# Three-product matmuls that stream their columns in descending order, in a one-core two-block model

## The chip, the cores and the metric

The kernel runs on one core of one Trainium2 chip. The metric is device time in microseconds (us), from the start to the end of one execution; the figure given is a median of several executions. Less is better.

## What is computed

Two model blocks over 512 tokens of width 2048, in float32. The first projects the tokens, runs an RWKV-7 branch and an HGRN-2 branch over them, projects back and normalizes. The second is a latent-attention layer (16 heads) followed by a differential-attention layer (8 heads), each with input projections, scores, softmax, values, a gate and an output projection.

```python
proj = jnp.einsum('btd,dc->btc', h, w_in[l])                 # first block: input projections
y = jnp.einsum('btc,cd->btd', concat([o_rwkv, o_hgrn]), w_out[l])
h = _layer_norm(ALPHA * h + y, ln_w[l], ln_b[l])
...
z = rms_norm(x, norm_g) @ w_in                               # second block, both layers
sc = jnp.einsum('bhqd,bhkd->bhqk', qi, k_t) * scale          # attention scores
...
return x + (o * jax.nn.silu(gate)) @ w_out
```

## The kernel before

Everything is kept transposed: 128 model columns on the partitions, the 512 tokens along the free dimension. A tile is 128 output columns by 512 tokens and is built in one PSUM bank (`proj0` to `proj3`) from 16 blocks of 128 input columns; the latent projections use 4 blocks.

A float32 product is made from parts. Weights and activations are each split into a high part in the type `fp32r` and the rest (`w_hi` and `w_lo`, `x_hi` and `x_lo`). One block of a tile is then three matmuls into the same bank: high by high, high by low, low by high. The helper `multiply` (L346) issues these three: L348, L349 and L350 of the profile. In each, the weight block of 128 by 128 is the stationary operand, loaded by a weight load of its own, and the activation block of 128 by 512 is the moving operand, which streams past it column by column, while the 512 sums are written or added to the 512 float32 columns of the bank.

`multiply` is called from five places: `project` (L352; the input projections of all stages), `out_half` (L1131; the three output projections and the gates), `mla_project` (the latent projections), and the score products of the two attention layers (`mla_heads_pe` and `diff_heads_pe`, into the `work` banks). Two kinds of `fp32r` matmul of the same shape stand outside it: L2176 and L2177, which add the rotary part to the latent attention's scores, and nine in `out_last_blocks` (L1167, L1170). All other matmuls (transposes, sums over rows, the recurrences) are plain float32.

The order of the TensorE instructions is written out by hand: each stage interleaves the products of the next tiles with the small matmuls of the heads in progress, so that TensorE has products to do while VectorE and ScalarE work. GpSimd (POOL) splits the weights (L320, L324) as the DMA queue of SyncE brings them in; four weight slots turn round. VectorE and ScalarE take finished tiles out of the banks. Semaphores tie the engines: `w_split` counts split weights, `w_used` finished products, `tile_free` banks taken.

For the recurrent stage `hgrn_mix_dve` already uses operands in descending order elsewhere, on ScalarE and VectorE: `straight_and_back` (L1249) gives two views of a row of four blocks, the blocks 0 and 2 in ascending order and the blocks 1 and 3 in descending order. L1339, L1427, L1450 and L1485 run once with each.

Of the kernel before, what the change touches and what calls it, by code (L numbers as in the profile page):

```python
# [205 lines left out]
def build(nc, io):  # L206
    stack = ExitStack()
    with stack:
# [136 lines left out]

        def multiply(pe, out, w_h, w_l, a_h, a_l, start, stop):  # L346

            pe.matmul(out, w_h, a_h, start=start, stop=False)  # L348
            pe.matmul(out, w_h, a_l, start=False, stop=False)  # L349
            return pe.matmul(out, w_l, a_h, start=False, stop=stop)  # L350

        def project(pe, unit, tile, bank, slot=0):  # L352

            for h in range(2):
                if h == 0 and not (isinstance(tile, int) and tile < 4):
                    pe.wait_ge(tile_free, tile - 3)
                s = (slot + h) % SLOTS
                for k in range(UNIT_KB):
                    b = h * UNIT_KB + k
                    if k % PIECE_KB == 0:  # L360
                        pe.wait_ge(w_split, PIECES * (unit + h) + k // PIECE_KB + 1)
                    mm = multiply(pe, proj[bank][:, :], hi_v[:, s, k], lo_v[:, s, k], xh[b], xl[b],
                                  b == 0, b == KB - 1)
                    if k == UNIT_KB - 1:
                        mm.then_inc(w_used, 1)
                    yield
# [764 lines left out]
        def out_half(pe, st_, i, j, h, ks=range(UNIT_KB)):  # L1131

            unit, tile = st_.unit + 8 * i + 4 * h + j, st_.tile + 4 * i + j
            if h == 0:
                pe.wait_ge(tile_free, tile - 3)
            s = (st_.unit + j) % SLOTS
            for k in ks:
                b = h * UNIT_KB + k
                if k % PIECE_KB == 0 or k == ks[0]:
                    pe.wait_ge(w_split, PIECES * unit + k // PIECE_KB + 1)  # L1140
                if b < st_.by_pool:
                    pe.wait_ge(pool_lo, b + 1)
                else:
                    pe.wait_ge(st_.lo.sem, st_.lo.done(f"lo{b}"))
                mm = multiply(pe, proj[j % 4][:, :], hi_v[:, s, k], lo_v[:, s, k],
                              st_.o_hi[b], st_.o_lo[b], b == 0, b == KB - 1)
                if k == UNIT_KB - 1:
                    mm.then_inc(w_used, 1)
                yield
# [925 lines left out]
        def mla_project(pe, i):  # L2075

            unit, tile = U_MLA + 4 * i, T_MLA + 7 * i
            for j in range(7):
                pe.wait_ge(w_split, PIECES * (unit + UNIT_OF[j] + 1))

                pe.wait_ge(tile_free, tile + (j - 2 if j < 3 else j - 3))
                s = (U_MLA + UNIT_OF[j]) % SLOTS
                for n, k in enumerate(BLOCKS_OF[j]):
                    b = LAT_OF[j] + n
                    mm = multiply(pe, proj[MLA_BANK(j)][:, :], hi_v[:, s, k], lo_v[:, s, k], lat_hi[:, b], lat_lo[:, b],
                                  n == 0, n == LB - 1)
                    if n == LB - 1:
                        mm.then_inc(mla_tile if j in (0, 3, 4) else w_used, 1)
                    yield
# [888 lines left out]
```

## Time and profile before

| | |
|---|---|
| median of 3 runs | 3097.61 us (3096.4 to 3098.13) |
| the profiled execution | 3098.78 us |
| its span, first to last instruction | 3096.9 us |
| TensorE (PE) busy | 3058.1 us, 99% of the span |
| weight loads (PEld), beside PE | 2481.5 us |
| VectorE (DVE) / ScalarE (ACT) / GpSimd (POOL) busy | 1533.8 / 802.7 / 2075.4 us |
| mean granted TensorE clock | 0.998 of full speed |

A profile row of a matmul shows its start and a modelled end that lies behind the start of the next one, since matmuls are pipelined. So the duration in a row (0.39 us for 128x512) is not what the matmul costs in a row of others; that is the distance from one start to the next.

### The profile page before, as it was taken

How to read it: one execution, taken by the hardware profiler on the slowest of the kernel's cores; microseconds unless marked ns; L12 is line 12 of the kernel's file. 1: busy time of each engine (PE TensorE's matmuls, PEld its weight loads, DVE VectorE, ACT ScalarE, POOL GpSimd, SP SyncE). 2: the span in 40 equal slices, each digit the busy share in tenths (PEclk: the TensorE clock that was granted, in tenths of full speed). 3: DMA queues.
4: the chain of work that ended last, by engine and by line, in shares of the span. 5: the costliest groups of instructions: out<-in, count | busy, mean ns of one | idle time of the engine just before them, and what ended most of it. 6: DMA issues, size and time to landing. Idle time of an engine off the chain costs nothing.

```text
span 3096.9 us, 60223 instructions
## 1 busy us (share of the span) xinstructions
PE 3058.1 (99%) x19614; PEld 2481.5 (80%) x19614; DVE 1533.8 (50%) x2996; ACT 802.7 (26%) x1552; POOL 2075.4 (67%) x3468
## 2 busy tenths in 40 slices
PE   8999999999999999999999999999999999999999
PEld 6777777788888788788778778888888888888787
DVE  5566555566576755711566673144244324423600
ACT  2333333233232203200355552021112112211300
POOL 7555555578788696987733456887666766776575
PEclk9999999999999999999999999999999999999999
DMA  5222122132222232333211112332222222222142
GB/s 162 63 63 63 58 61 63 57 92 82 76 82 79 75 94 79 83 96 95 76 41 34 47 41 79 97 94 81 84 79 68 88 75 77 79 81 81 55 129 88
DMA packets 461253, 239.61 MB, mean 77 GB/s; under 512 B 27917, under 2 KB 456392, under 8 KB 461128
## 3 DMA queue, kind: packets, MB, share of 16 engines
q1 hardware_dynamic: 457148, 232.14, 25.8%
q10 hardware_dynamic: 3980, 5.63, 0.5%
q8 instruction: 99, 1.62, 0.2%
q14 instruction: 26, 0.21, 0.0%
HBM read 233.52 MB, written 4.19 MB: 77 GB/s over the span
## 4 chain that ended last, share of the span: by engine, by line
PE 91%; DVE 5%; issue 1%; ACT 1%; DMA 0%; POOL 0%; SPq 0%; DVEq 0%; ACTq 0%; PEldq 0%; POOLq 0%
PE proj L348 25%; PE proj L350 24%; PE proj L349 24%; PE work L2613 2%; PE work L2195 2%; PE work L2188 1%; PE work L348 1%; PE work L349 1%; PE work L350 1%; PE work L729 1%; PE work L743 1%; PE work L1307 1%; PE work L1560 1%; PE work L1546 1%; DVE lat_sq L1850 0%
## 5 line engine op out<-in xcount | busy, mean ns | idle before, releaser
L320 POOL TENSOR_SCALAR w_hi<-raw_weights 128x256 fp32r<-128x256 f32 x1728 | 784.0, 462 | 987.9 <-DMA raw_weights<-w_in 340.4
L324 POOL TENSOR_TENSOR w_lo<-raw_weights,w_hi 128x256 fp32r<-128x256 f32 x1728 | 1354.3, 794 | 0.0
L348 PE MATMUL proj<-x_hi,w_hi 128*128 128x512 f32 x2976 | 1209.0, 406 | 6.6 <-DVE x_lo L1838 4.2
L350 PE MATMUL proj<-x_hi,w_lo 128*128 128x512 f32 x2976 | 1171.2, 394 | 0.0
L349 PE MATMUL proj<-x_lo,w_hi 128*128 128x512 f32 x2976 | 1164.5, 391 | 0.0
L348 PEld LDWEIGHTS proj<-x_hi,w_hi 128*128 128x128 f32 x2976 | 560.2, 188 | 138.7 <-POOL w_lo L324 12.8
L350 PEld LDWEIGHTS proj<-x_hi,w_lo 128*128 128x128 f32 x2976 | 559.8, 188 | 125.1
L349 PEld LDWEIGHTS proj<-x_lo,w_hi 128*128 128x128 f32 x2976 | 560.8, 188 | 111.9 <-issue 2.2
L348 PE MATMUL proj<-o_hi,w_hi 128*128 128x512 f32 x253 | 100.4, 397 | 1.2 <-POOL w_lo L324 0.6
L350 PE MATMUL proj<-o_hi,w_lo 128*128 128x512 f32 x253 | 99.7, 394 | 0.0
L349 PE MATMUL proj<-o_lo,w_hi 128*128 128x512 f32 x253 | 99.1, 392 | 0.0
L348 PE MATMUL proj<-lat_hi,w_hi 128*128 128x512 f32 x224 | 93.4, 417 | 2.3 <-DVE mla_q L2282 2.0
L2749 DVE TENSOR_TENSOR diff_v<-proj,diff_rinv_all 128x512 f32<-128x512 f32 x16 | 11.1, 692 | 164.7 <-PE proj L350 164.7
L2678 ACT ACTIVATE diff_exp<-diff_scores,diff_rows,diff_small 128x512 f32<-128x512 f32 x64 | 52.2, 816 | 145.5 <-DVE diff_rows L2810 145.5
L350 PE MATMUL proj<-lat_hi,w_lo 128*128 128x512 f32 x224 | 88.4, 394 | 0.0
L349 PE MATMUL proj<-lat_lo,w_hi 128*128 128x512 f32 x224 | 87.8, 392 | 0.0
L2249 ACT ACTIVATE mla_exp<-mla_scores,mla_rows,mla_small 128x512 f32<-128x512 f32 x64 | 52.1, 815 | 106.8 <-DVE mla_rows L2348 106.8
L2390 DVE TENSOR_TENSOR y_group<-mix,proj 128x512 f32<-128x512 f32 x16 | 11.0, 688 | 136.4 <-PE proj L350 136.4
L2195 PE MATMUL work<-gate_tanh,mla_v_tok 128*128 128x128 f32 x512 | 67.6, 275 | 0.0
L2613 PEld LDWEIGHTS work<-diff_probs_keys,diff_v_tok 128*128 128x128 f32 x512 | 62.2, 192 | 2.7
L2195 PEld LDWEIGHTS work<-gate_tanh,mla_v_tok 128*128 128x128 f32 x512 | 62.8, 192 | 0.7
L2613 PE MATMUL work<-diff_probs_keys,diff_v_tok 128*128 128x128 f32 x512 | 62.4, 275 | 0.0
(497 smaller groups left out, 3928.8 us busy)
## 6 DMA issues: line engine op xcount, KB each, us to landing
raw_weights<-w_in SPq DMA_DIRECT2D x260, 256.0 KB, 3.1
raw_weights<-b_w_in SPq DMA_DIRECT2D x256, 256.0 KB, 3.1
raw_weights<-a_w_in SPq DMA_DIRECT2D x100, 256.0 KB, 3.2
raw_weights<-w_out SPq DMA_DIRECT2D x64, 256.0 KB, 2.9
raw_weights<-a_w_out SPq DMA_DIRECT2D x64, 256.0 KB, 2.9
raw_weights<-b_w_out SPq DMA_DIRECT2D x64, 256.0 KB, 3.0
raw_weights<-a_w_kv_up SPq DMA_DIRECT2D x32, 256.0 KB, 2.8
mix<-x SPq DMA_DIRECT2D x4, 1024.0 KB, 8.8
```

The lines of the kernel that those rows point to most:

```text
L320: pool.tensor_scalar(part(hi_v, s, q), part(raw_v, s, q), 1.0, 1.0, ALU.mult, ALU.mult).then_inc(hi_done, 1)
L324: pool.tensor_tensor(part(lo_v, s, q - 1), part(raw_v, s, q - 1), part(hi_v, s, q - 1).bitcast(F32), ALU.subtract).then_inc(w_split, 1)
L348: pe.matmul(out, w_h, a_h, start=start, stop=False)
L349: pe.matmul(out, w_h, a_l, start=False, stop=False)
L350: return pe.matmul(out, w_l, a_h, start=False, stop=stop)
L729: mm = pe.matmul(work[Y_BANKS[q]][HEADS[h ^ 1 ^ q], c64(c)], nb[hs, n, 0], tri[hs, c64(n)], start=True, stop=True)
L743: mm = pe.matmul(work[X_BANKS[q]][hs, c32(c)], y_m[at, c64(NC_H * q + c)], odd if q else tri_over[at, c32(c)], start=True, stop=True)
L1307: mm = pe.matmul(work[2 + n % 2][:, gs], ke[n % 2][:, gs], qe[n % 2][:, gs], start=True, stop=True)
L2195: mm = pe.matmul(work[2 + k % 2][:, 0:P], m_vt[h][:, cs], m_pt[k % 2][:, cs], start=(c == 0), stop=(c == TB - 1))
L2249: act.activation(m_e[k % 2][:, :], m_sc[k % 2][:, :], ACT.Exp, bias=m_row[:, 2 + k % 2:3 + k % 2], scale=m_small[:, k:k + 1], accum_out=m_ ...
L2613: mm = pe.matmul(work[3][:, x * P:(x + 1) * P], d_vt[:, 256 * c + x * P:256 * c + (x + 1) * P], d_pt[:, c * P:(c + 1) * P], start=(c == 0) ...
L2678: act.activation(d_e[c][:, :], d_sc[c][:, :], ACT.Exp, bias=d_row[:, 2 + c:3 + c], scale=d_small[:, 4 * c + k:4 * c + k + 1], accum_out=d_ ...
```

## The change

`multiply` turns the column order of three of its operands around before it issues the three matmuls: the bank and both parts of the moving operand. The stationary operands stay. Column 511 of the activations goes in first and its sums go to column 511 of the bank, then 510, and so on to column 0. Each sum lands where it did, so the engines that read the bank afterwards are unchanged. No instruction is added or removed, and no wait.

```diff
         def multiply(pe, out, w_h, w_l, a_h, a_l, start, stop):
 
+            out, a_h, a_l = out[:, ::-1], a_h[:, ::-1], a_l[:, ::-1]
             pe.matmul(out, w_h, a_h, start=start, stop=False)
             pe.matmul(out, w_h, a_l, start=False, stop=False)
             return pe.matmul(out, w_l, a_h, start=False, stop=stop)
```

## Rows read from the trace of the kernel before

**Rows 1.** Page, parts 1 and 2: span, engines, busy tenths and clock.

```profile
span 3096.9 us, 60223 instructions
PE 3058.1 (99%) x19614; PEld 2481.5 (80%) x19614; DVE 1533.8 (50%) x2996; ACT 802.7 (26%) x1552; POOL 2075.4 (67%) x3468
...
PE   8999999999999999999999999999999999999999
...
PEclk9999999999999999999999999999999999999999
```

**Rows 2.** Page, part 4: the chain that ended last, shares of the span.

```profile
PE 91%; DVE 5%; issue 1%; ACT 1%; DMA 0%; POOL 0%; SPq 0%; DVEq 0%; ACTq 0%; PEldq 0%; POOLq 0%
PE proj L348 25%; PE proj L350 24%; PE proj L349 24%; PE work L2613 2%; PE work L2195 2%; PE work L2188 1%; PE work L348 1%; PE work L349 1%; PE work L350 1%; PE work L729 1%; PE work L743 1%; PE work L1307 1%; PE work L1560 1%; PE work L1546 1%; DVE lat_sq L1850 0%
```

**Rows 3.** Busy time by window, whole span: L348, L349, L350 alone, one row each.

```profile
0.00:3097.00 3097.00, 1457.08 (x3581) 674.12 (x3581) 1.00 0.27 77
0.00:3097.00 3097.00, 1401.73 (x3581) 674.83 (x3581) 1.00 0.27 77
0.00:3097.00 3097.00, 1409.36 (x3581) 673.40 (x3581) 1.00 0.27 77
```

**Rows 4.** Timeline of PE (start, duration, instruction): 15 products back to back.

```profile
2299.68 0.39 PE L349 MATMUL proj<-x_lo,w_hi 128*128 128x512 f32 x1
2299.91 0.39 PE L350 MATMUL proj<-x_hi,w_lo 128*128 128x512 f32 x1
...
2302.89 0.39 PE L348 MATMUL proj<-x_hi,w_hi 128*128 128x512 f32 x1
```

**Rows 5.** Timeline of PE: seven products back to back in another stretch.

```profile
1263.70 0.63 PE L349 MATMUL proj<-x_lo,w_hi 128*128 128x512 f32 x1
...
1266.26 0.63 PE L349 MATMUL proj<-x_lo,w_hi 128*128 128x512 f32 x1
```

**Rows 6.** Windows (PE, PEld, DVE, ACT, POOL busy; PEclk; DMA; GB/s): four stretches.

```profile
1263.70:1266.20 2.50, 2.50 (x7) 1.99 (x6) 1.64 (x10) 0.00 (x0) 2.17 (x5) 0.50 0.13 38
1280.00:1320.00 40.00, 40.00 (x177) 32.81 (x176) 23.94 (x32) 6.36 (x8) 39.56 (x61) 1.00 0.34 92
2250.00:2500.00 250.00, 250.00 (x1254) 208.04 (x1253) 101.88 (x206) 50.28 (x102) 165.11 (x291) 1.00 0.26 76
2299.70:2302.80 3.10, 3.10 (x15) 2.56 (x14) 0.00 (x0) 0.00 (x0) 2.07 (x5) 1.00 0.35 105
```

**Rows 7.** Lines run ascending and descending (ns min/median/max, first and last start).

```profile
L1339 ACT ACTIVATE hy<-proj x16: 378/381/385, 637.1 to 1008.9; 128x256 f32<-128x256 f32 x16
...
L1427 DVE TENSOR_TENSOR hg_tmp<-hg_tmp,hy x16: 418/424/849, 642.7 to 1012.2; 128x256 f32<-128x256 f32 x16
...
L1485 DVE TENSOR_TENSOR k_level<-hg_tmp,work x112: 272/275/281, 656.6 to 1046.6; 128x128 f32<-128x128 f32 x112
```

**Rows 8.** Timeline of ACT: one pair of L1339, ascending then descending.

```profile
637.15 0.66 ACT L1339 ACTIVATE hy<-proj 128x256 f32<-128x256 f32 x2 [3.92 <-PE proj L350]
```

**Rows 9.** Line L743 (ns min/median/max): moving operand in one run, and broken.

```profile
L743 PE MATMUL work<-rw_tri_over,rw_tri_y x640: 211/219/240, 93.2 to 602.1; 64*64 64x32 f32 x160
L743 PE MATMUL work<-rw_tri_t,rw_tri_y x640: 219/219/240, 93.2 to 602.1; 64*64 64x32 f32 x160
```

**Rows 10.** Timeline of PE: one score block of the latent attention.

```profile
1535.27 0.40 PE L348 MATMUL work<-mla_sq_part 128*128 128x512 f32 x1
1535.50 0.39 PE L349 MATMUL work<-mla_k_part,mla_sq_part 128*128 128x512 f32 x1
1535.73 0.40 PE L350 MATMUL work<-mla_sq_part,mla_q_part 128*128 128x512 f32 x1
1535.96 0.39 PE L2176 MATMUL work<-mla_k_rope_hi,mla_sq_part 128*128 128x512 f32 x1
1536.19 0.39 PE L2177 MATMUL work<-mla_k_rope_lo,mla_sq_part 128*128 128x512 f32 x1
1536.42 0.40 PE L348 MATMUL proj<-lat_hi,w_hi 128*128 128x512 f32 x1
```

## The prediction

> **What bounds the kernel now.** I read the engine totals first. TensorE is busy for 3058.1 of 3096.9 us, in every fortieth of the span at 80% or more, at the full granted clock [rows 1]. What is left is 38.8 us of idle time on TensorE. The chain of waits says the same: 91% of it lies on TensorE, and the three lines of `multiply` alone carry 73% into the `proj` banks and 3% into the `work` banks [rows 2]. So this kernel is a queue of matmuls, and its time is their number by the distance between their starts.
>
> Then I looked for that number and that distance. The three lines have 3581 matmuls each, 10743 together [rows 3]. In a stretch that has nothing but products, 15 starts lie between 2299.68 and 2302.89, so 14 steps take 3.21 us: 0.2293 us per product [rows 4], at the full clock [rows 6]. By that, 10743 products take 2463 us, 80% of the span. The stretch from 2250 to 2500 shows how little slack there is: TensorE is busy for 250.00 of 250 us [rows 6]. Whatever a product gains or loses in its step, the whole kernel gains or loses 10743 times; 10 ns are 107 us, or 3.5%. That is why an edit with no new instruction deserves a sum at all.
>
> What one step consists of can be read from a second stretch. At half the clock (0.50 granted, so 1.2 GHz [rows 6]), seven products start between 1263.70 and 1266.26: six steps in 2.56 us, 0.4267 us each [rows 5]. If the streaming of 512 columns were all of it, the full clock of 2.4 GHz would halve that to 0.2133 us. The step there is 0.2293 us, so at most 0.0160 us of it is something else than streaming, and 0.2133 us is 512 columns at 2.4 columns per ns.
>
> **The change part by part.** Three access patterns of each product are turned. The number of matmuls, weight loads, waits and semaphore steps is the same, so nothing moves in any queue, and no engine waits for something new. ScalarE and VectorE read a bank only after the last product of a tile, and its sums stand where they stood; they notice nothing. Weight loads read the stationary operand, which is not turned. Adding into a bank needs no price of its own: column c of one product is touched one full step after column c of the one before, in ascending and in descending order alike. At the borders (L2176 and L2177 still ascend into a bank that three descending products have just filled [rows 10]; nine products at the start of an output stage do likewise) the distance for one end of the bank is shorter, at 128 + 9 places of 10743. I put these at nothing.
>
> So the sum has one open term: may a product's 512 columns be read from SBUF, and written to PSUM, backwards at the same 2.4 columns per ns? No row of TensorE shows a descending operand, so I bound it from both sides.
>
> The lower end is nothing. ScalarE's L1339 copies 256 columns twice, first into ascending and then into descending places of SBUF: all 16 take 378 to 385 ns [rows 7], and the second of a pair starts 0.66 - 0.38 = 0.28 us behind the first [rows 8]. VectorE's L1427 writes SBUF and its L1485 reads PSUM in both directions, with 424 and 275 ns for the middle one, and L1485 from 272 to 281 over 112 instructions [rows 7] (half of the 16 runs of L1427 descend, and its median lies 6 ns above its minimum, so the 849 is an exception and not the descending half). So neither memory charges for the direction as such. But the pace is what limits this evidence: 256 columns in 0.28 us is 0.9 columns per ns, and TensorE needs 2.4. A path that moves two neighbouring columns at a time in ascending order and one at a time in descending order would look free from ScalarE and VectorE.
>
> The upper end is therefore a stream at half speed. The row for 1.2 columns per ns is the slow stretch: 0.4267 us per product [rows 5], or 0.1974 us more, times 10743: 2121 us. If the 0.0160 us that don't stream come on top, the step is 0.2293 + 0.2133 = 0.4426 us, and the sum 2292 us.
>
> I take nothing. Both ends rest on rows of this kernel, but the first rests on the two memories themselves read and written backwards, and neighbours remain neighbours: column 511 and 510 are next to each other in memory, exactly as 0 and 1 are. A path that works on pairs of columns gets the same pairs, since 512 is even and the row is walked from its end. A gain is left to the rivals: streaming can't get faster than one column per clock, so only the 0.0160 us of each step could shrink, and I see nothing in them that belongs to the order of columns.
>
> Here a rule of the Trainium skill speaks against the change. On TensorE the trace has only ascending writes, one column behind the other, at 0.2293 us per product [rows 4]. The page "PSUM — Partial Sum Buffer", section "Specifications (TRN2)", gives PSUM lines of 8 bytes, two float32 values, and says that any non-contiguous access pattern slows matmuls significantly; "Advanced Engine Details and Errata", section "PSUM Cachelines", adds that every two consecutive elements should be contiguous. By these the question is whether a step of minus one counts as contiguous, which neither page says and no row here shows. If it does, the sum stays at nothing; if it does not, the half-speed case below holds.
>
> **The rivals.**
> (a) Half speed, on the side of SBUF or of PSUM: the address path joins two columns only when the second lies behind the first. For it: TensorE streams 2.4 columns per ns [rows 4], 2.6 times what the engines with descending rows do [rows 8], so such joining may well be what feeds it. Against it: the two columns of a pair are still neighbours. It decides at the first product, since nothing hides it: TensorE is full [rows 6]. Time: 3098.8 + 2121 = 5220 us, up to 3098.8 + 2292 = 5391 us with the rest on top; it could swallow at most the 38.8 us in which TensorE now waits [rows 1], so 5181 us at the least. The waits would be gone and GpSimd, now 67% busy, would be at some 40%.
> (b) A price at the start of each product, to set up a pattern that isn't the plain one. The nearest row is L743, with the same shape once over one run of 32 columns and once over a broken run: medians of 219 and 219 ns, minima of 211 and 219 [rows 9]. So at most 8 ns, by 10743: 86 us, 3185 us.
> (c) Faster: the 0.0160 us beyond streaming shrink because the last column of one product and the first of the next meet otherwise. All of it would be 172 us: 2927 us. GpSimd would stand in the way in places, as from 1280 to 1320, where it is busy for 39.56 of 40 us [rows 6]. I know of no row that speaks for it.
> (d) The change does not do what it says: since output and moving operand are turned together, whoever lowers the instruction could turn both back. The time would be that of before, and the trace would be the same.
>
> **How the numbers follow.** No change through equal streaming 0.50, and (d) 0.05, both at the time of before; (a) 0.31; (b) 0.09; (c) 0.05. The profiled execution stands at 3098.78 us, 1.2 us above the median of the runs; with a sum of nothing the forecast is that median, 3097.6 us. A measurement of this kernel can tell some 0.2% from no change, which is 6.2 us, so the likeliest case's own range is 3091 to 3104 us. Without (a), three in ten cases would be left out, so the range reaches over (b) and (a) to its upper end, 3091 to 5395 us; only (c) is left out. Faster by over 0.2%: 0.05, from (c). Within 0.2%: 0.55. Slower by over 0.2%: 0.40, from (a) and (b).
>
> **What the profile afterwards would show.** If I am right, 14 steps of products at the full clock again take 3.2 us, TensorE is busy for 99% of some 3097 us, and each of the three lines has 3581 matmuls of unchanged duration. The score blocks hold their own comparison: L348 to L350 descend, L2176 and L2177 right behind them ascend, with the same shape and type [rows 10]. Under (a) the first three would be 0.43 us or more apart and the last two still 0.23 us, with the granted clock at full speed; under (b) the difference would be some ns and the same for every product; under (c) below 0.2293 us. If L2176 and L2177 slow down too, the order of the addition into a bank has a price that I put at nothing. The forecast falls if the step of a product, away from waits, changes by more than half a nanosecond (6 us over 10743).

## The result and the profile after

The changed kernel takes 3138.4 us (median of 4, 3136.72 to 3140.32) beside 3097.86 us for the kernel before. The ratio is 1.0131, with an interval from 1.0115 to 1.0147: slower by 40.5 us, or 1.3%.

The page of the kernel after, parts 1, 2 and 4 (it answers to [rows 1, 2]; the lines of the code are one further down):

```profile
span 3136.2 us, 60223 instructions
PE 3097.2 (99%) x19614; PEld 2481.8 (79%) x19614; DVE 1518.2 (48%) x2996; ACT 802.8 (26%) x1552; POOL 2058.9 (66%) x3468
...
PEclk9999999999999999999999999999999999999999
...
PE 92%; DVE 5%; issue 1%; ACT 1%; DMA 0%; DVEq 0%; SPq 0%; ACTq 0%; PEldq 0%
```

The span has grown by 39.3 us and TensorE's busy time by 39.1 us, from 3058.1 to 3097.2. Its idle time is 39.0 us, beside 38.8 before. The same 19614 matmuls ran, the granted clock is the same, and the busy time of the weight loads moved by 0.3 us. So nothing new is waited for: the matmuls themselves come at a slower pace.

Busy time by window, whole span, for L349, L350 and L351 alone (L348, L349 and L350 of before, [rows 3]; columns: window, length, PE busy, weight loads, clock, DMA share, GB/s):

```profile
0.00:3137.00 3137.00, 1473.01 (x3581) 674.75 (x3581) 1.00 0.26 76
0.00:3137.00 3137.00, 1422.70 (x3581) 675.40 (x3581) 1.00 0.26 76
0.00:3137.00 3137.00, 1422.66 (x3581) 673.80 (x3581) 1.00 0.26 76
```

Counts are equal, and each of the three lines is longer, by 13 to 21 us; the rows overlap, so what counts is the distance between starts. The best place to measure it is the end of the last stage, where 168 products run back to back in every full-length kernel of this study. The last 164 of them are used. Timeline of PE, first and last of these 164, kernel before:

```profile
3050.47 0.39 PE L349 MATMUL proj<-x_lo,w_hi 128*128 128x512 f32 x1
...
3087.77 0.40 PE L350 MATMUL proj<-x_hi,w_lo 128*128 128x512 f32 x1
```

The same, kernel after:

```profile
3088.92 0.40 PE L350 MATMUL proj<-x_lo,w_hi 128*128 128x512 f32 x1
...
3126.96 0.40 PE L351 MATMUL proj<-x_hi,w_lo 128*128 128x512 f32 x1
```

Before, 163 steps take 37.30 us, 228.8 ns each; after, 38.04 us, 233.4 ns each. That is 4.5 ns for a product in a long row. The whole difference, 40.5 us over 10743 products, is 3.8 ns: in rows of 4 to 12 products between small matmuls the rise is only 2.7 ns per product.

At half the clock nothing has changed. Timeline of PE and the window, kernel after, where [rows 5, 6] had six steps in 2.56 us at a clock of 0.50:

```profile
1259.60 0.63 PE L351 MATMUL proj<-x_hi,w_lo 128*128 128x512 f32 x1
...
1262.16 0.63 PE L351 MATMUL proj<-x_hi,w_lo 128*128 128x512 f32 x1
```

```profile
1259.60:1262.20 2.60, 2.60 (x8) 2.02 (x7) 2.60 (x1) 0.00 (x0) 2.60 (x5) 0.50 0.16 45
```

Again six steps in 2.56 us. So in these rows the price exists at 2.4 GHz and not at 1.2 GHz. That points to a limit which doesn't slow down with TensorE's clock; no run shows where it lies.

### The profile page after: what moved, and what is told of

The parts are those of the page before. It is cut to its first block, busy times and chain, and to the rows that moved or that the text cites. A ratio compares the mean times of both kernels' runs of the same rounds, so it can differ in the third digit from the quotient of the medians.

```text
span 3136.2 us, 60223 instructions
## 1 busy us (share of the span) xinstructions
PE 3097.2 (99%) x19614; PEld 2481.8 (79%) x19614; DVE 1518.2 (48%) x2996; ACT 802.8 (26%) x1552; POOL 2058.9 (66%) x3468
## 4 chain that ended last, share of the span: by engine, by line
PE 92%; DVE 5%; issue 1%; ACT 1%; DMA 0%; DVEq 0%; SPq 0%; ACTq 0%; PEldq 0%
PE proj L349 25%; PE proj L350 24%; PE proj L351 24%; PE work L2614 2%; PE work L2196 2%; PE work L2189 1%; PE work L349 1%; PE work L350 1%; PE work L351 1%; PE work L730 1%; PE work L744 1%; PE work L1308 1%; PE work L1561 1%; PE work L1547 1%; DVE lat_sq L1851 0%
## 5 line engine op out<-in xcount | busy, mean ns | idle before, releaser
L349 PE MATMUL proj<-x_hi,w_hi 128*128 128x512 f32 x2976 | 1221.9, 411 | 5.7 <-DVE x_lo L1839 3.8
L350 PE MATMUL proj<-x_lo,w_hi 128*128 128x512 f32 x2976 | 1182.2, 397 | 0.0
L351 PE MATMUL proj<-x_hi,w_lo 128*128 128x512 f32 x2976 | 1182.1, 397 | 0.0
L349 PEld LDWEIGHTS proj<-x_hi,w_hi 128*128 128x128 f32 x2976 | 560.5, 188 | 150.0 <-issue 13.8
L351 PEld LDWEIGHTS proj<-x_hi,w_lo 128*128 128x128 f32 x2976 | 559.9, 188 | 135.4
L350 PEld LDWEIGHTS proj<-x_lo,w_hi 128*128 128x128 f32 x2976 | 561.1, 189 | 118.8 <-issue 2.2
L349 PE MATMUL proj<-o_hi,w_hi 128*128 128x512 f32 x253 | 102.1, 404 | 0.0
L350 PE MATMUL proj<-o_lo,w_hi 128*128 128x512 f32 x253 | 100.7, 398 | 0.0
L351 PE MATMUL proj<-o_hi,w_lo 128*128 128x512 f32 x253 | 100.6, 398 | 0.0
L349 PE MATMUL proj<-lat_hi,w_hi 128*128 128x512 f32 x224 | 94.0, 420 | 2.3 <-DVE mla_q L2283 2.0
L351 PE MATMUL proj<-lat_hi,w_lo 128*128 128x512 f32 x224 | 89.0, 397 | 0.0
L350 PE MATMUL proj<-lat_lo,w_hi 128*128 128x512 f32 x224 | 88.9, 397 | 0.0
```

## The experiments

Each kernel is the kernel before with `multiply` changed as shown. "Step" is the distance between starts in the last 164 products, worked out as above, unless another place is named.

**Read or write.** One of the two turned, the other plain.

```diff
+            a_h, a_l = a_h[:, ::-1], a_l[:, ::-1]
```

> Only the moving operand is read backwards; PSUM is written in ascending order, so every projected tile and score block holds its columns in reverse: a part of the computation is changed. Seen so far: with both turned, the step between products at the full clock grows from 229.4 to 233.4 ns (4.0 ns, 43 us over 10743 products), while at half the clock it is 426.7 ns in both kernels. Theory R (the backward read costs the 4.0 ns): step 233.4 ns, time 3138 us. Theory W (the backward write costs it): step 229.4 ns, time 3098 us. Theory P (the pairing of both orders counts, one alone is worse): step above 233.4 ns, more than 3138 us.

```diff
+            out = out[:, ::-1]
```

> Only PSUM is written backwards; the moving operand is read in ascending order, so tiles and score blocks again hold their columns in reverse. Theory R: step 229.4 ns, 3098 us. Theory W: step 233.4 ns, 3138 us. Theory P: above 233.4 ns. If read and write each cost a part, the two steps of this run and of the one with the read alone lie between 229.4 and 233.4 and their rises add up to 4.0 ns.

The read alone: 3137.53 us, ratio 1.0126 (1.0109 to 1.0143). The write alone: 3097.87 us, ratio 1.0001 (0.9992 to 1.0011). Timeline of PE, the last 164 products, the read backwards:

```profile
3090.47 0.40 PE L350 MATMUL proj<-x_lo,w_hi 128*128 128x512 f32 x1
...
3128.50 0.40 PE L351 MATMUL proj<-x_hi,w_lo 128*128 128x512 f32 x1
```

The same, the write backwards:

```profile
3053.06 0.39 PE L350 MATMUL proj<-x_lo,w_hi 128*128 128x512 f32 x1
...
3090.37 0.40 PE L351 MATMUL proj<-x_hi,w_lo 128*128 128x512 f32 x1
```

38.03 us against 37.31 us: steps of 233.3 and 228.9 ns. The whole price is in the read of the moving operand from SBUF; PSUM takes its columns in descending order for nothing. Theory R stands, W and P fall.

**What of the read.** Other orders, for read and write alike, so each sum lands where it belongs.

```diff
+            out, a_h, a_l = (v.rearrange("p (h c) -> p h c", h=2)[:, ::-1, :] for v in (out, a_h, a_l))
```

> Both operands in two ascending runs, columns 256 to 511 first and 0 to 255 after: not one plain run, but ascending inside it. Theory S (a price at the start for any pattern that isn't one plain run from column 0): step 233.4 ns, 3138 us. Theory B (only going backwards from one column to the next costs): step 229.4 ns, 3098 us; with one jump back of 512 columns in it, at most some tenths of a ns more.

Two ascending runs, the upper first: 3097.96 us, ratio 1.0000 (0.9991 to 1.0010), step 228.8 ns. A pattern that is not one plain run costs nothing by itself.

```diff
+            out, a_h, a_l = (v.rearrange("p (c h) -> p c h", h=2)[:, ::-1, :] for v in (out, a_h, a_l))
```

> The read alone carries the price (233.4 against 229.4 ns per product, 0.4267 us at half the clock either way); what it is in the read is open. Here 256 pairs of columns from the last to the first, ascending inside each pair, for read and write. Theory F (a late first column: the stream starts at the end of the row): 233.4 ns, 3138 us. Theory L (going backwards from group to group costs a little each time, 4.0 ns over the row): 233.4 ns, 3138 us. Theory I (order inside a pair of neighbours): 229.4 ns, 3098 us.

```diff
+            out, a_h, a_l = (v.rearrange("p (c h) -> p c h", h=2)[:, :, ::-1] for v in (out, a_h, a_l))
```

> Pairs of columns from the first to the last, but backwards inside each pair (1, 0, 3, 2, and so on), for read and write. Theory I: 233.4 ns, 3138 us. Theory L: 229.4 ns, 3098 us, since the row is walked upwards. Theory F: 229.4 ns if what counts is the end of the row at which the stream starts, 3098 us.

```diff
+            out, a_h, a_l = (v.rearrange("p (c h) -> p c h", h=4)[:, :, ::-1] for v in (out, a_h, a_l))
```

> Groups of four columns (16 bytes) from the first to the last, backwards inside each group. Theory I in a wider sense (order inside 16 bytes, which pairs alone might not show): 233.4 ns, 3138 us. Theories L and F (the direction in which the row is walked, the end at which it starts): 229.4 ns, 3098 us.

Pairs from the last to the first: 3136.67 us, ratio 1.0131 (1.0111 to 1.0151), step 233.3 ns. Backwards inside pairs: 3098.39 us, 0.9997 (0.9987 to 1.0008). Backwards inside fours: 3096.42 us, 0.9998 (0.9988 to 1.0008). Both have a step of 228.8 ns. So the order inside 16 bytes is free; walking the row from high to low addresses costs, with pairs as with single columns. Timeline of PE, the last 164 products, the pairs from last to first:

```profile
3088.90 0.40 PE L350 MATMUL proj<-x_lo,w_hi 128*128 128x512 f32 x1
...
3126.93 0.40 PE L351 MATMUL proj<-x_hi,w_lo 128*128 128x512 f32 x1
```

And backwards inside fours:

```profile
3050.07 0.39 PE L350 MATMUL proj<-x_lo,w_hi 128*128 128x512 f32 x1
...
3087.37 0.40 PE L351 MATMUL proj<-x_hi,w_lo 128*128 128x512 f32 x1
```

```diff
+            out, a_h, a_l = (v.rearrange("p (h c) -> p h c", h=2)[:, :, ::-1] for v in (out, a_h, a_l))
```

> Two runs, columns 255 to 0 and then 511 to 256, both backwards. Theory L (each backward step a little): 233.4 ns, 3138 us, as with one run. Theory F with a price for every start of a backward run: 237.4 ns, 3179 us; with a price for the first column of an instruction alone: 233.4 ns. Theory I is not told apart from L here.

Two backward runs: 3136.0 us, ratio 1.0129 (1.0109 to 1.0149), step 233.4 ns, as with one. No price per run, and none for starting at the row's end, since these runs start at columns 255 and 511.

**Mixed directions.**

```diff
-            pe.matmul(out, w_h, a_h, start=start, stop=False)
+            back = lambda v: v[:, ::-1]
+            pe.matmul(back(out), w_h, back(a_h), start=start, stop=False)
             pe.matmul(out, w_h, a_l, start=False, stop=False)
-            return pe.matmul(out, w_l, a_h, start=False, stop=stop)
+            return pe.matmul(back(out), w_l, back(a_h), start=False, stop=stop)
```

> The first and third product of each block backwards, the second ascending, so at two of three borders the order turns round. If each backward product pays for itself (R or W): two thirds of the price, mean step 232.1 ns, 3125 us. Theory M (what counts is where the last column of one product and the first of the next lie): two of three borders now meet at the same end of the bank, so the mean step falls below 229.4 ns or rises above 233.4 ns, 3098 us or less, or 3145 us or more.

3125.57 us, ratio 1.0093 (1.0076 to 1.0110): two thirds of the price in time, as by theory R. Product by product it isn't so neat: in the last 164 products the step is 233 to 234 ns behind each of the three, the ascending one too, with a mean of 233.3 ns where theory R gave 232.1:

```profile
3073.72 0.40 PE L350 MATMUL proj<-x_lo,w_hi 128*128 128x512 f32 x1
...
3111.75 0.40 PE L351 MATMUL proj<-x_hi,w_lo 128*128 128x512 f32 x1
```

So in a long row a product's step depends on its neighbour as well, and theory R's sum by products is met in time only. Theory M's own figures didn't come.

**Larger groups.**

```diff
+            out, a_h, a_l = (v.rearrange("p (c h) -> p c h", h=16)[:, :, ::-1] for v in (out, a_h, a_l))
```

> 32 groups of 16 columns (64 bytes) from the first to the last, backwards inside each group, all 512 columns, read and write. Going backwards inside 16 bytes was free. If each step back from one 16 bytes to the 16 before costs (theory L, fine), three of four do: 232.4 ns, 3127 us. If reads are fetched in 64 bytes or more (theory L, coarse), and for theory F: 229.4 ns, 3098 us.

```diff
+            out, a_h, a_l = (v.rearrange("p (c h) -> p c h", h=16)[:, ::-1, :] for v in (out, a_h, a_l))
```

> The counterpart: 32 groups of 16 columns from the last to the first, ascending inside each. Theory L, fine: one of four steps from 16 bytes to the next goes back, 230.4 ns, 3109 us. Theory L, coarse, and theory F: 233.4 ns, 3138 us.

Backwards inside groups of 64 bytes: 3468.3 us, ratio 1.1192 (1.1170 to 1.1214). Groups of 64 bytes from last to first: 3173.59 us, ratio 1.0241 (1.0221 to 1.0261). Neither theory gave these. Timeline of PE, last 164 products, backwards inside the groups:

```profile
3414.20 0.43 PE L350 MATMUL proj<-x_lo,w_hi 128*128 128x512 f32 x1
...
3457.66 0.43 PE L351 MATMUL proj<-x_hi,w_lo 128*128 128x512 f32 x1
```

And the groups from last to first:

```profile
3124.60 0.40 PE L350 MATMUL proj<-x_lo,w_hi 128*128 128x512 f32 x1
...
3163.35 0.40 PE L351 MATMUL proj<-x_hi,w_lo 128*128 128x512 f32 x1
```

Steps of 266.6 and 237.7 ns. A row of 512 columns has 32 such groups. With each group backwards, the walk steps back by 16 bytes three times and then ahead over seven: 37.8 ns over 32 groups, 1.2 ns per group. With the groups from last to first, it is 8.9 ns over the plain step, 0.3 ns per group. So the price is not one of "backward" as such: rows walked upwards group by group can cost more than the row walked downwards throughout. The nearest reading is that it counts whether the next 16 bytes are the ones ahead, and how far off they are. It is argued, not shown: groups between 16 and 64 bytes were not tried, and in both runs read and write are turned together, so how much of 37.8 and 8.9 ns is the read's is open. The write alone was tried only with the whole row turned.

**Does it grow with the columns?** First, products of two lengths in turn: the second and third of a block with 256 columns.

```diff
+            part = lambda v: v[:, 0:256]
             pe.matmul(out, w_h, a_h, start=start, stop=False)
-            pe.matmul(out, w_h, a_l, start=False, stop=False)
-            return pe.matmul(out, w_l, a_h, start=False, stop=stop)
+            pe.matmul(part(out), w_h, part(a_l), start=False, stop=False)
+            return pe.matmul(part(out), w_l, part(a_h), start=False, stop=stop)
```

> The second and third product of each block take only columns 0 to 255 (the first is whole), ascending: the low parts of columns 256 to 511 are left out of every projection and score. It is the base for the next run, for the step behind the second and third product. If streaming bounds the step, it is 229.4 less 256 columns at 2.4 per ns: about 123 ns; if the weight load and its handover do (188 ns from a matmul's start), it stays above 188 ns. GpSimd's 2075 us of weight splitting then bounds the whole kernel: some 2200 to 2500 us.

The same with `part = lambda v: v[:, 0:256][:, ::-1]`:

> The same with the 256 columns of the second and third product backwards, for read and write. Theory L (a little for each step backwards): the step behind such a product grows by 2.0 ns against the run with 256 plain columns. Theory F (a price per instruction, whatever its length): by 4.0 ns. Theory H (the price is hidden as soon as the stream isn't what ends last, as at half the clock): by 0.

2737.08 and 2719.2 us in one execution each, above the 2200 to 2500 us expected. The mean step behind the second product is 120.9 ns plain and 119.7 ns backwards (3581 each), near the figure for streaming; where the full clock was granted it is 118.1 and 117.2 ns (3469 and 3481). So there is no price here. That fits neither L nor F; it is the nothing of theory H. The lengths were then measured by themselves, with all products but those of a tile's first block shortened (`SEQ if start else 384`, then 256):

```diff
+            out, a_h, a_l = (v[:, 0:SEQ if start else 384] for v in (out, a_h, a_l))
```

> All products but those of a tile's first block take columns 0 to 383 only, ascending: the last 128 tokens get the first block alone. Base for the next run. In long rows of products the step is 228.9 ns with 512 columns and was 118 to 119 between two products of 256; a line through these gives 173 to 174 ns here.

> The same with all products backwards. In long rows, 512 columns cost 233.3 against 228.9 ns, 4.45 ns more. Theory L (in proportion to columns): 3.3 ns more than the run with 384 plain columns. Theory F (per instruction): 4.4 ns more. Theory C (collision with the weight load, which reads for about as long whatever the stream's length): some other difference, of either sign, as with 256 columns, where it was 0 to -2.5 ns per product.

> As with 384 columns, but 256: all products but those of a tile's first block take columns 0 to 255 only, ascending. From 228.88 ns at 512 and 173.38 at 384 columns in long rows, 0.4336 ns per column and 6.9 ns beside them: 117.9 ns here.

> The same backwards. Theory L (in proportion; 233.33 at 512 and 176.68 at 384 columns give 0.4426 ns per column and 6.7 beside them): 120.0 ns, 2.1 more than plain. Theory F: 4.4 more. If the weight loads, which need about 107 ns of reading each, set the step at this length: no difference.

Timeline of PE, a long row of each, 384 columns plain (115 starts):

```profile
2659.12 0.34 PE L349 MATMUL proj<-x_hi,w_hi 128*128 128x384 f32 x1
...
2678.88 0.39 PE L349 MATMUL proj<-x_hi,w_hi 128*128 128x512 f32 x1
```

384 columns backwards (115 starts):

```profile
2648.86 0.34 PE L349 MATMUL proj<-x_hi,w_hi 128*128 128x384 f32 x1
...
2669.00 0.40 PE L349 MATMUL proj<-x_hi,w_hi 128*128 128x512 f32 x1
```

256 columns plain, a row of the faster kind (43 starts):

```profile
1877.12 0.28 PE L349 MATMUL proj<-x_hi,w_hi 128*128 128x256 f32 x1
...
1881.88 0.39 PE L349 MATMUL proj<-x_hi,w_hi 128*128 128x512 f32 x1
```

256 columns plain, a row of the more frequent kind (42 starts):

```profile
1974.56 0.28 PE L350 MATMUL proj<-x_lo,w_hi 128*128 128x256 f32 x1
...
1979.39 0.40 PE L349 MATMUL proj<-x_hi,w_hi 128*128 128x512 f32 x1
```

256 columns backwards (43 starts):

```profile
2060.07 0.28 PE L349 MATMUL proj<-x_hi,w_hi 128*128 128x256 f32 x1
...
2065.11 0.40 PE L349 MATMUL proj<-x_hi,w_hi 128*128 128x512 f32 x1
```

384 columns: 173.3 and 176.7 ns. 256 columns: 113.3 or 117.8 ns plain and 120.0 ns backwards. Of the rows of at least 12 products, 33 stand at 113.3, 62 at 117.8 and one at 118.2 ns in plain order, while backwards 99 of 100 stand at 120.0 and one at 119.5 ns. The backward steps of 120.0, 176.7 and 233.3 ns lie on one line: 0.4427 ns per column and 6.7 ns beside it, where 2.4 columns per ns would be 0.4167. So backwards the stream itself is slower, in proportion to its columns. The two rates differ by a sixteenth, as if the backward stream lost one column's time in every 16 columns, which are 64 bytes; why 16, no run shows. Theory F falls: 4.4 ns more than plain would have been 177.7 ns at 384 columns. Theory L holds: 120.0 ns was its figure before the run, though its rise of 2.1 ns is met only against the rows at 117.8 ns; against those at 113.3 ns the rise is 6.7 ns. Theory H does not hold in these rows. The plain order has no such line: its 256 columns stand either at 2.4 columns per ns with the same 6.7 ns beside it (256/2.4 + 6.7 = 113.4) or 4.5 ns above that. The times of these four (2761.08, 2752.43, 2706.96 and 2697.47 us, one execution each) say nothing of the price: with the shorter products TensorE is no longer full (busy for 82% of the span with 256 plain columns), and other engines set part of the time.

**The weight load as the other reader.** The weight load of the next product reads SBUF while this product streams. Here it reads one column 128 times:

```diff
+            w_h, w_l = (v[:, 0:1].to_broadcast([P, P]) for v in (w_h, w_l))
```

> The stationary operand of every product is its first column read 128 times (step 0), so every output column of a tile is the same: a part of the computation is changed, its amount is not. The weight load then stays on one place in SBUF. All columns ascending. Theory C: the 228.9 ns of a step contain collisions with the weight load, so the step falls, at the most to the 213.3 ns of pure streaming. Theories L and F: 228.9 ns as before.

The same, with read and write turned as in the change:

> The same with read and write backwards. Theory C: the price of going backwards against the run with one weight column is gone or differs clearly from 4.45 ns. Theories L and F: 4.45 ns more than that run, 233.3 ns if that run stands at 228.9.

3114.78 and 3137.04 us, one execution each. Timeline of PE, last 164 products, plain:

```profile
3066.05 0.39 PE L350 MATMUL proj<-x_lo,w_hi 128*128 128x512 f32 x1
...
3103.81 0.40 PE L351 MATMUL proj<-x_hi,w_lo 128*128 128x512 f32 x1
```

And backwards:

```profile
3088.00 0.40 PE L351 MATMUL proj<-x_lo,w_hi 128*128 128x512 f32 x1
...
3126.03 0.40 PE L352 MATMUL proj<-x_hi,w_lo 128*128 128x512 f32 x1
```

231.7 ns plain, 233.3 ns backwards: the price falls from 4.5 to 1.7 ns, and it is the plain order that got slower, against theory C's own figure of a fall. So in these rows the pattern of the weight load's read acts on the plain stream's step, and not on that of the backward one. That the two reads collide is the nearest explanation; it is not shown, since no run takes the weight load away.

## Why the prediction was wrong

The forecast was no change, 3097.6 us; the kernel became slower by 1.3%. Its 3138.4 us lie inside the stated range of 3091 to 5395 us, but that is luck: rivals (a) and (b) had made the range so wide, and neither was the cause. The forecast's own sign of being wrong, a step changed by more than half a nanosecond, came with 4.5 ns.

**What held.** The kernel's time is the number of products by their step: 10743 of them, no new wait, the idle time equal, all of the loss in TensorE's busy time. The remark that 10 ns would be 107 us was the right scale: 3.8 ns made 40.5 us. Turning the operands added no instruction and nothing was turned back on the way, so rival (d) falls.

**The step that failed** is the choice of the lower end for the one open term, the price of a product's 512 columns read and written backwards. It measured 4.5 ns per product in a long row and 3.8 ns over all, 40.5 us in sum, and all of it is in the read from SBUF. I took nothing because neighbours stay neighbours: a path that moves pairs of columns gets the same pairs. That much is true (backwards inside pairs and inside fours is free, and so is the write), but it wasn't the right question. The order in which the groups of 16 bytes themselves are read counts, and there I had no row. The evidence for nothing was ScalarE's and VectorE's descending rows, at 0.9 columns per ns, and I had said myself what they can't show. They also make neither access of the change, which reads SBUF and writes PSUM backwards: L1339 and L1427 write SBUF backwards, and L1485 reads PSUM backwards. Of the four lines of that kind, the one that reads SBUF backwards I did not use, L1450 of the kernel before:

```profile
L1450 DVE TENSOR_TENSOR hg_tmp<-hg_tmp,hg_tmp x16: 611/958/959, 651.8 to 1020.8; 128x256 f32<-128x256 f32 x16
```

It would have misled me too: of its eight ascending executions seven take 955 to 959 ns and one 612, of its eight descending ones six take 956 to 959 ns and two 611 or 612. So it shows no price, at 0.4 columns per ns or less. At half the clock, 1.2 columns per ns, the backward read is free on TensorE too. So those rows were true and too slow.

**The upper end** was not far-fetched in kind, only in size: the stream is slower, to 0.4427 ns per column against 0.4167 at the full rate, and not to twice that. Rival (a) falls on both sides, PSUM and SBUF. Rival (b) came nearest in time (up to 86 us), but not in mechanism: no price per product or per run. Rival (c) falls, though its question was a good one: part of the 0.0160 us beyond streaming is not fixed. An estimate: of 228.8 ns, 213.3 are streaming; if the 6.7 ns beside the backward line and beside the rows at 113.3 ns stand in every plain product too, the other 8.8 are stalls of the plain stream. At 256 columns rows without any are on record (113.3 ns); at 512 columns none is.

**On the two rules.** In the trace, descending writes cost nothing (ratio 1.0001), so by "PSUM — Partial Sum Buffer" (the Trainium skill, "Specifications (TRN2)") a step of minus one, or pairs turned round, would have to count as contiguous. For the read, "SBUF — State Buffer" (the Trainium skill, "Specifications (TRN2)") gives 16-byte lines, asks for at least two hits per line for full bandwidth, and says that each cross to a new line pays a penalty. Here every order has four hits per line and as many crosses as any other, and yet the step is 228.8 ns upwards and 233.3 ns with the read alone backwards. The measurement decides: hits and crosses alone don't set the rate, the order of the lines does too.

**The comparison inside the score blocks** was less clean than I had thought. Timeline of PE, kernel after, one score block (it answers to [rows 10]):

```profile
1549.70 0.40 PE L349 MATMUL work<-mla_sq_part 128*128 128x512 f32 x1
...
1550.40 0.40 PE L2177 MATMUL work<-mla_k_rope_hi,mla_sq_part 128*128 128x512 f32 x1
1550.64 0.39 PE L2178 MATMUL work<-mla_k_rope_lo,mla_sq_part 128*128 128x512 f32 x1
1550.87 0.40 PE L349 MATMUL proj<-lat_hi,w_hi 128*128 128x512 f32 x1
```

The two ascending matmuls have slowed down as well: over 64 blocks the step between them is 235.4 ns on average, after 231.9. I had set that down as a sign that adding into a bank in the other order has a price. With the write alone turned it stays at 231.9 ns, and with the read alone turned it is 235.3 ns, so it isn't that: the price of the read reaches over to a neighbour, as in the run with the middle product ascending.

**What stays open.** Why the order of 16-byte groups matters, what the write adds in the runs with 64-byte groups, and how the weight load takes part. A version faster than the kernel before did not come out of it.

## What to carry to other kernels

Where TensorE is full at its full clock, let the moving operand be read upwards through SBUF (shown here for float32 matmuls of 128x512, each with its own weight load); a reversed order, if one is needed, is free in the write to PSUM (or inside 16 bytes of the read). Evidence from an engine that runs at under half of TensorE's rate bounds nothing for TensorE at its full clock. An edit inside the helper that issues 10743 matmuls is worth a probe of each operand by itself: two runs settled here which side of the matmul paid.

## What was not expected of the hardware

- A product's plain step is not one number: 256 columns stood at 113.3 or 117.8 ns in rows of one kernel, and single steps of 512 columns go round 226, 229 and 232 ns, while backwards they are 233 or 234 throughout the last 164 products.
- Taking 64-byte groups upwards but each group backwards, in read and write, cost 37.8 ns per product (266.6 ns), more than eight times what the wholly backward row cost.
- At half the clock a product of 512 columns takes 0.427 us in either direction, so a slower clock hides the price completely.
